# Updating the matrix states of samples 2 to 7 in the mLSTM layer on GpSimd, with scaled values and one addition per sample

## The chip, the cores and the metric

The kernel runs on one core of one Trainium2 chip. The metric is the device time of one execution in microseconds. One core has TensorE (PE, matrix products), VectorE (DVE), ScalarE (ACT), GpSimd (POOL) and SyncE (SP, which only issues DMAs here). Each engine runs its own instruction stream in order; semaphores tie the streams together. VectorE and ScalarE read and write SBUF and PSUM, GpSimd works on SBUF.

## The reference

One inference step of a two-layer recurrent decoder, for a prompt of 256 tokens and 8 samples of one token each (264 columns in all). Layer 1 is an mLSTM mixer followed by a top-2-of-8 mixture of experts. For a sample the mixer's state update is, for each of 4 heads, with a 128 x 256 matrix state:

```
C_new = w_c * C + k_scaled v^T          # C: (head, 128, 256), one per sample
x = LayerNorm(ALPHA * x + mix)          # after the mixer's output projection
logits = x @ w_router                   # 8 experts, the best two are taken
x = LayerNorm(ALPHA * x + moe(x))
```

`C_new` of every sample is an output of its own. Nothing later in the step reads it: the sample's output is worked out from the old state.

## The kernel before

Features lie on the 128 partitions and the 264 tokens along the free dimension. Every weight tile (128 x 1024 float32) is loaded by SyncE into a ring of four slots, rounded by ScalarE into `whi` (L1383, and L1858 in the mixture), and VectorE subtracts to get the rest `wlo` (L1949, and L2632 in the mixture); TensorE multiplies in three terms (L597 to L599). The order of all work is written out by hand, engine by engine.

The stretch of the change is the end of layer 1's mixer. TensorE's `out_projection` makes eight output tiles ("mix", k = 0 to 7), 24 matmuls each. VectorE takes each tile as it comes in `out_tile(2, k)`: it adds the residual (L2165 or L2180), with a base made for two tiles at once at k = 2, 4, 6 (L2173), and makes the `wlo` of the tile four further on for k < 4. At k = 5 and 6 it sums up for the mean (L2209, L2210, L2215) and for the squares (L2193, L2198, L2202, L2204). TensorE's last tile (k = 7) starts only when `based` says that the base of k = 6 is made (`open_square_sums`), because its sums reuse that bank; in its middle it also takes VectorE's partial sum (`dsum_ready`). Then `layernorm(2)` follows: VectorE centres (L2219) and scales (L2224) in pieces, ScalarE writes `X` (L1575), TensorE makes the router's logits and turns them for VectorE, which ranks the tokens from L2637 on.

Between these steps stands the state update. ScalarE first scales the old state of sample b by w_c (L1721, four instructions, then `kv_ready`). GpSimd has earlier loaded the sample's value row into all partitions, by DMA, into `vb1[b]` (L2864, 128 x 1024). VectorE's `new_sample_state(b, first, n)` then does for each head `Cs = vb1 * ki + Cs` (L2496, 128 x 256). It is called with half a sample each in k = 0 to 3 (samples 0 and 1), a whole sample each in k = 4, 5, 6 (samples 2, 3, 4), and three times after `layernorm(2)` (samples 5, 6, 7). After each sample `cnew_ready` rises. GpSimd waits for 8 of it and stores the state (`o_Cs`, 4 MB); ScalarE waits for it before it writes the turned tokens (`xtok`), since these lie where the value rows lay; VectorE's ranking, which writes to the same place, comes after it by program order.

The mixture of experts follows: 8 experts of 84 weight tiles each, about 1 ms, and then the last LayerNorm.

Of the kernel before, what the change touches and what calls it, by code (L numbers as in the profile page):

```python
# [28 lines left out]
ALU = mybir.AluOpType  # L29
# [5 lines left out]
KD = D // P  # L35
NP_ = 256
NS = 8
# [14 lines left out]
MH = 4  # L52
MDV = 256
# [11 lines left out]
NSPLIT = 4  # L65
# [11 lines left out]

SILU_AT = {W13_AT[_b] + (11 if _b < NBLK - 1 else 10): _b for _b in range(NBLK)}
TURNED_AT = {(W13_AT[_b + 1] + 3 if _b < NBLK - 1 else W2_AT[_b - 1] + 1) + NSPLIT: _b for _b in range(NBLK)}
TURN_BANK, SLOT_BANK, FIRST_SLOT_BANK = 6, 7, 5  # L80
GATHER_BANK = [7, 2]
SCATTER_BANK = [6, 7, 3, 2, 4, 5, 6, 7]
# [42 lines left out]
def bc(ap, shape):  # L125

    return ap.to_broadcast(list(shape))


def decoder_step(nc, A):  # L130

    ctx = ExitStack()
    with ctx:
# [7 lines left out]
        def in_arena(name, shape, dt, col):  # L141

            assert col + int(np.prod(shape[1:])) <= ARENA
            return nc.alloc_sbuf_tensor_at(name, shape, dt, offset=ARENA_AT + 4 * col)

        def sem(name):
            return ctx.enter_context(nc.semaphore(name))
# [21 lines left out]
        state = in_arena("state", [P, STATE], F32, ARENA - STATE)  # L169
# [22 lines left out]
        def region(cols, rows=P):  # L192
            a = cur[0]
            cur[0] += cols
            assert cur[0] <= ARENA - STATE, cur[0]
            return arena[0:rows, a:a + cols]
# [44 lines left out]
        def chunks(t):  # L241
# [25 lines left out]
        vb1 = [qkf[:, 0:D], qkf[:, D:2 * D], vtokf[:, 0:D], vtokf[:, D:2 * D], arena[:, DK_AT:DK_AT + D],  # L267
               arena[:, DK_AT + D:DK_AT + 2 * D], ogf[:, 0:D], ogf[:, D:2 * D]]
# [7 lines left out]
        ki = region(MH * NS).rearrange("p (h b) -> p h b", h=MH)  # L276
# [13 lines left out]
        Cs = state[:, 0:8192].rearrange("p (h b n) -> p h b n", h=MH, b=NS)  # L290
# [73 lines left out]
        vrow1_ready, vrow1_stored, vb1_loaded = sem("vrow1_ready"), sem("vrow1_stored"), [sem(f"vb1_loaded{b}") for b in range(NS)]  # L364
        qn_ready, kv_ready, cnew_ready = sem("qn_ready"), sem("kv_ready"), sem("cnew_ready")
# [15 lines left out]
        y_psum, yh_ready, yl_ready = sem("y_psum"), sem("yh_ready"), sem("yl_ready")  # L381
        lgT_ready, gt_ready, sc_psum, sc_added = sem("lgT_ready"), sem("gt_ready"), sem("sc_psum"), sem("sc_added")
        out_ready = sem("out_ready")
        stored0, stored1, stored = sem("stored0"), sem("stored1"), sem("stored")
        cp_stored = [sem(f"cp_stored{h}") for h in range(MH)]

# [977 lines left out]
        def _(act):  # L1364
# [519 lines left out]
            def expert(j, last=False):  # L1884
                nc.scalar.preload_act_table_set("silu_and_others")
                for g in range(AHEAD, GPJ):
                    round_granule(j, g)
                    if g in SILU_AT:
                        b = SILU_AT[g]
                        act.wait_ge(granule_used, j * GPJ + (W13_AT[b] + 8 + NSPLIT))  # L1890
                        A_(sE, bank[2 * (b % 2)], ACT.Silu).then_inc(silE_ready, 1)  # L1891
                    if g in TURNED_AT:
                        b = TURNED_AT[g]
                        act.wait_ge(t_psum, j * NBLK + (b + 1))
# [39 lines left out]
        def _(dve):  # L1934
# [9 lines left out]
            def rest_of_tiles(first, last):  # L1944

                for g in range(first, last):
                    load, part, _ = tiles[g]
                    dve.wait_ge(high_ready, g + 1)
                    V.tensor_tensor(wlo[:, g % NSPLIT, :], ring[:, load % RING, part * D:(part + 1) * D],  # L1949
                                    whi[:, g % NSPLIT, :].bitcast(F32), ALU.subtract).then_inc(low_ready, 1)  # L1950
# [212 lines left out]
            def residual(n, k):  # L2163

                V.scalar_tensor_tensor(out=R[:, k, :], in0=X[:, k, :], scalar=ALPHA, in1=see(dve, ("mix", n, k))[:, 0:N],  # L2165
                                       op0=ALU.mult, op1=ALU.add).then_inc(r_ready, 1)
                dve.wait_ge(r_ready, KD * n + k + 1)
                dve.nop().then_inc(freed(("mix", n, k)), 1)

            def base(n, k):  # L2170

                dve.wait_ge(shift_ready, n + 1)
                V.scalar_tensor_tensor(out=R[:, k:k + 2, :], in0=X[:, k:k + 2, :], scalar=ALPHA,  # L2173
                                       in1=bc(shift_bank(n)[:, 0:N].unsqueeze(1), [P, 2, N]),
                                       op0=ALU.mult, op1=ALU.subtract).then_inc(based, 1)

            def centred_residual(n, k):

                dve.wait_ge(based, 3 * n + k // 2)
                V.tensor_tensor(R[:, k, :], R[:, k, :], see(dve, ("mix", n, k))[:, 0:N], ALU.add).then_inc(r_ready, 1)  # L2180
                dve.wait_ge(r_ready, KD * n + k + 1)
                dve.nop().then_inc(freed(("mix", n, k)), 1)

            def centred_first(n):

                dve.wait_ge(shift_ready, n + 1)
                V.tensor_tensor(R[:, 0:2, :], R[:, 0:2, :], bc(shift_bank(n)[:, 0:N].unsqueeze(1), [P, 2, N]), ALU.subtract)\
                    .then_inc(shifted, 1)

            def first_squares(n):  # L2190

                dve.wait_ge(sq_ready, max(squares_at(n, k) for k in range(4)))
                own.settle(V.tensor_tensor(SQ[:, 0:2, :], SQ[:, 0:2, :], SQ[:, 2:4, :], ALU.add))  # L2193
# [12 lines left out]
            def sum_to_fifth(n):  # L2206

                dve.wait_ge(r_ready, KD * n + 6)
                own.settle(V.tensor_tensor(SQ[:, 6:8, :], R[:, 2:4, :], R[:, 4:6, :], ALU.add))  # L2209
                own.settle(V.tensor_tensor(SQ[:, 7, :], SQ[:, 6, :], SQ[:, 7, :], ALU.add))  # L2210

            def sum_to_sixth(n):

                dve.wait_ge(r_ready, KD * n + 7)
                V.tensor_tensor(SQ[:, 7, :], SQ[:, 7, :], R[:, 6, :], ALU.add).then_inc(dsum_ready, 1)  # L2215
# [55 lines left out]
            def out_tile(n, k, g=None, state=None):  # L2271

                if k < 2:
                    residual(n, k)
                else:
                    if k % 2 == 0:
                        base(n, k)
                    centred_residual(n, k)
                    if k == 3:
                        centred_first(n)  # L2280
                if g is not None:
                    rest_of_tiles(g, g + 1)
                if state is not None:
                    new_sample_state(*state)
                if k == 5:
                    sum_to_fifth(n)
                if k == 6:
                    sum_to_sixth(n)
                    first_squares(n)
                    own.settle(more_squares(n))  # L2290
                    last_squares(n)
# [199 lines left out]
            def new_sample_state(b, first, n):  # L2491

                dve.wait_ge(vb1_loaded[b], 16)
                dve.wait_ge(kv_ready, b + 1)
                for h in range(first, first + n):
                    own.start(V.scalar_tensor_tensor(out=Cs[:, h, b, :], in0=vb1[b][:, h * MDV:(h + 1) * MDV],  # L2496
                                                     scalar=ki[:, h, b:b + 1], in1=Cs[:, h, b, :], op0=ALU.mult, op1=ALU.add))
                if first + n == MH:
                    own.wait()
                    dve.nop().then_inc(cnew_ready, 1)  # L2500
# [116 lines left out]
            tile(23)  # L2617
            for k in range(NSPLIT):
                out_tile(2, k, g=TOUT1 + NSPLIT + k, state=(k // 2, 2 * (k % 2), 2))
            for k in range(NSPLIT, KD - 1):  # L2620
                out_tile(2, k, state=(k - 2, 0, MH))
            out_tile(2, 7)
            layernorm(2)
            for b in range(5, NS):
                new_sample_state(b, 0, MH)
            dve.wait_ge(x_ready, KD * 3)

            def rest_of_granule(j, g):
# [5 lines left out]

            wait_layer1_stored(dve)
            dve.wait_ge(token_ready, 4)
            own.start(V.memset(L, 0.0))  # L2637
            for t, (t0, n) in enumerate(TT):
                own.start(V.tensor_scalar(picked[:, t, 0:1], token[:, 0:1], float(t0 - N), None, ALU.add))
# [107 lines left out]
            def expert(j, last=False):  # L2747
# [3 lines left out]
                for g in range(AHEAD, GPJ):  # L2751
                    rest_of_granule(j, g)
                    if g in SILU_AT:
# [3 lines left out]
                                               op0=ALU.mult, op1=ALU.mult).then_inc(hb_ready, 1)  # L2757
                    if g in TURNED_AT:
                        b = TURNED_AT[g]
                        dve.wait_ge(hTh_ready, j * NBLK + (b + 1))  # L2760
# [48 lines left out]
        def _(pool):  # L2809
            Pv = nc.gpsimd  # L2810
# [46 lines left out]
            for b in range(NS):  # L2857
                if b == 2:
                    pool.wait_ge(psum_ready, J[("C", MH - 1)] + 1)
                if b == 6:  # L2860
                    pool.wait_ge(cout_ready, MH)
                    pool.dma_start(A["o_Cp"][:, MH - 1], Cout[:, (MH - 1) % 2, :]).then_inc(cp_stored[MH - 1], 16)
                    pool.wait_ge(xl_ready, 5 * KD)
                pool.dma_start(vb1[b], bc(vrows[b:b + 1], [P, D])).then_inc(vb1_loaded[b], 16)  # L2864
            pool.wait_ge(cnew_ready, NS)
            pool.dma_start(A["o_Cs"], state[:, 0:8192]).then_inc(stored, 16)

# [142 lines left out]
```

## Time and profile before

| | us |
|---|---|
| median of 3 runs | 1563.39 |
| lowest and highest of 3 | 1562.75, 1568.23 |
| span of the profiled execution | 1562.3 |

The profile is one execution. Its span is 1.1 us under the median of the runs and 0.4 us under the lowest run. Start times below are from the span's start. In the busy shares of the whole span TensorE stands at 97%, VectorE at 81%, ScalarE at 71% and GpSimd at 3%. A share says little of one stretch, so the views of single stretches count here: windows with the busy time of each engine, the chain of work that ended last, and the instructions of one engine in order of time. In such a row the first number is the start, the second the time, and the bracket tells how long the engine had been idle and who released it.

### The profile page before, as it was taken

The numbers are of one execution on the slowest core, as the hardware profiler recorded it, in microseconds if no ns is written. First come the engines' busy times: TensorE is split into PE (matmuls) and PEld (weight loads), VectorE is DVE, ScalarE is ACT, GpSimd is POOL, SyncE is SP. The second block draws the span as 40 slices with busy tenths as digits, with TensorE's granted clock in tenths as the row PEclk, the third lists the DMA queues.
The fourth block names the chain that finished last, engine by engine and source line by source line (L and its number), as shares of the span: only waits on it lengthen the run. The fifth ranks groups of instructions, "written<-read, shape, count | busy, mean of one in ns | idle before, by whom it ended". The sixth has DMA issues, their size and how long they took to land.

```text
span 1562.3 us, 24282 instructions
## 1 busy us (share of the span) xinstructions
PE 1516.0 (97%) x8520; PEld 1308.2 (84%) x8520; DVE 1266.8 (81%) x1537; ACT 1101.9 (71%) x1390; POOL 39.4 (3%) x56
## 2 busy tenths in 40 slices
PE   8998999999899899999999999999999999999996
PEld 8888899998788868888888888888888888888884
DVE  5634766666865779999999999999999999999895
ACT  6435644445755658788788788788788788788774
POOL 0000000000001000000000000000000000000000
PEclk9998999999999999999999999999999999999998
DMA  9441655673534449999999999999999999999990
GB/s 359 136 144 56 189 189 190 216 284 108 219 132 176 170 179 357 376 378 383 366 389 382 365 388 382 368 381 377 374 383 376 378 379 378 373 385 371 392 349 36
DMA packets 56340, 461.40 MB, mean 295 GB/s; under 512 B 7185, under 2 KB 7385, under 8 KB 24145
## 3 DMA queue, kind: packets, MB, share of 16 engines
q1 hardware_dynamic: 48672, 424.25, 70.3%
q0 software_dynamic: 5680, 26.91, 5.4%
q10 hardware_dynamic: 1920, 9.35, 1.5%
q8 instruction: 42, 0.69, 0.2%
q14 instruction: 26, 0.21, 0.0%
HBM read 446.19 MB, written 15.89 MB: 296 GB/s over the span
## 4 chain that ended last, share of the span: by engine, by line
PE 81%; issue 9%; DVE 5%; ACT 2%; DMA 1%; SPq 0%; POOL 0%; DVEq 0%; ACTq 0%; POOLq 0%
PE bank L597 24%; PE bank L599 24%; PE bank L598 24%; PE bank L1271 1%; DMA ysum<-yrow,sum_at 1%; DVE state L2496 1%; PE bank L592 1%; DVE wlo L1949 1%; PE bank L746 1%; PE bank L1234 1%; DVE arena L2353 0%; DMA m<-in_m 0%; PE bank L1243 0%; PE bank L743 0%; ACT X L1575 0%
## 5 line engine op out<-in xcount | busy, mean ns | idle before, releaser
L2632 DVE TENSOR_TENSOR wlo<-ring,whi 128x1024 fp32r<-128x1024 f32 x672 | 805.7, 1223 | 68.5 <-ACT whi L1858 30.6
L1858 ACT ACTIVATE whi<-ring 128x1024 fp32r<-128x1024 f32 x672 | 711.7, 1065 | 174.5 <-PE bank L599 165.6
L597 PE MATMUL bank<-whi,high 128*128 128x512 f32 x1344 | 532.5, 396 | 0.6 <-DVE low L2722 0.6
L599 PE MATMUL bank<-whi,low 128*128 128x512 f32 x1344 | 525.1, 391 | 0.0
L598 PE MATMUL bank<-wlo,high 128*128 128x512 f32 x1344 | 524.5, 390 | 0.0
L599 PEld LDWEIGHTS bank<-whi,low 128*128 128x128 f32 x1344 | 252.8, 188 | 53.7
L597 PEld LDWEIGHTS bank<-whi,high 128*128 128x128 f32 x1344 | 252.8, 188 | 52.8 <-DVE wlo L2632 1.4
L598 PEld LDWEIGHTS bank<-wlo,high 128*128 128x128 f32 x1344 | 253.2, 188 | 49.8
L597 PE MATMUL bank<-high,whi 128*128 128x264 f32 x928 | 272.0, 293 | 11.2 <-DVEq L2358 5.9
L598 PE MATMUL bank<-low,whi 128*128 128x264 f32 x928 | 266.5, 287 | 0.0
L599 PE MATMUL bank<-high,wlo 128*128 128x264 f32 x928 | 266.3, 287 | 0.0
L1949 DVE TENSOR_TENSOR wlo<-ring,whi 128x1024 fp32r<-128x1024 f32 x134 | 162.0, 1224 | 110.9 <-ACT whi L1383 105.4
L1383 ACT ACTIVATE whi<-ring 128x1024 fp32r<-128x1024 f32 x134 | 141.6, 1059 | 144.3 <-PE bank L599 135.2
L597 PEld LDWEIGHTS bank<-high,whi 128*128 128x128 f32 x928 | 178.2, 192 | 17.5 <-issue 8.4
L598 PEld LDWEIGHTS bank<-low,whi 128*128 128x128 f32 x928 | 178.3, 192 | 0.2
L599 PEld LDWEIGHTS bank<-high,wlo 128*128 128x128 f32 x928 | 177.5, 191 | 0.0
L1398 ACT ACTIVATE arena<-bank 128x264 f32<-128x264 f32 (+5 forms) x79 | 33.1, 434 | 44.3 <-PE bank L599 36.4
L2304 DVE TENSOR_TENSOR arena<-arena,bank 128x264 f32<-128x264 f32 x22 | 9.5, 430 | 40.0 <-PE bank L599 38.7
L2756 DVE SCALAR_TENSOR_TENSOR arena<-arena,bank 128x512 f32<-128x512 f32 x56 | 41.5, 741 | 0.0
L2761 DVE TENSOR_TENSOR low<-bank,high 128x512 fp32r<-128x512 f32 x56 | 38.2, 683 | 0.0
L1891 ACT ACTIVATE arena<-bank 128x512 f32<-128x512 f32 x56 | 32.6, 582 | 2.3 <-PE bank L599 2.3
L1271 PEld LDWEIGHTS bank<-con,arena 128*128 128x128 f32 x224 | 27.9, 141 | 7.0
(396 smaller groups left out, 1065.9 us busy)
## 6 DMA issues: line engine op xcount, KB each, us to landing
ring<-in_w_moe SPq DMA_DIRECT2D x224, 1536.0 KB, 8.7
ring<-in_w_in SPq DMA_DIRECT2D x24, 1024.0 KB, 5.0
ring<-in_w SPq DMA_DIRECT2D x22, 1024.0 KB, 4.8
ring<-in_w SPq DMA_DIRECT2D x7, 1536.0 KB, 7.5
ring<-in_w_out SPq DMA_DIRECT2D x4, 1536.0 KB, 6.8
state<-in_state ACTq DMA_DIRECT2D x1, 4096.0 KB, 14.7
arena<-vrows POOLq DMA_DIRECT2D x8, 512.0 KB, 5.5
o_Cs<-state POOLq DMA_DIRECT2D x1, 4096.0 KB, 12.4
```

The source lines that it names most:

```text
L597: pe.matmul(out, xh, wh, start=start, stop=False)
L598: pe.matmul(out, xh, wl, start=False, stop=False)
L599: return pe.matmul(out, xl, wh, start=False, stop=stop)
L1271: mm = pe.transpose(bank[TURN_BANK][:, i * P:(i + 1) * P], hb[:, i * P:(i + 1) * P], ident)
L1383: A_(whi[:, g % NSPLIT, :], ring[:, load % RING, part * D:(part + 1) * D], ACT.Copy).then_inc(high_ready, 1)
L1398: return A_(out, see(act, name)[0:rows, 0:n], func, **kw)
L1858: A_(whi[:, g % NSPLIT, :], ring[:, s % RING, (g % 3) * D:(g % 3 + 1) * D], ACT.Copy).then_inc(whi_ready, 1)
L1891: A_(sE, bank[2 * (b % 2)], ACT.Silu).then_inc(silE_ready, 1)
L1949: V.tensor_tensor(wlo[:, g % NSPLIT, :], ring[:, load % RING, part * D:(part + 1) * D], whi[:, g % NSPLIT, :].bitcast(F32), ALU.subtract). ...
L2632: V.tensor_tensor(wlo[:, g % NSPLIT, :], ring[:, s % RING, (g % 3) * D:(g % 3 + 1) * D], whi[:, g % NSPLIT, :].bitcast(F32), ALU.subtract) ...
L2756: V.scalar_tensor_tensor(out=hb, in0=sE, scalar=slot[:, 1:2], in1=bank[2 * (b % 2) + 1], op0=ALU.mult, op1=ALU.mult).then_inc(hb_ready, 1)
L2761: V.tensor_tensor(hTl[:, b % 2].rearrange("p f n -> p (f n)"), bank[TURN_BANK], hTh[:, b % 2].bitcast(F32).rearrange("p f n -> p (f n)"), ...
```

## The change

VectorE updates samples 0 and 1 as before. Samples 2 to 7 go to GpSimd, behind its last value load. It multiplies each head's values in place by `ki` (four instructions of 128 x 256), waits for its own four, and adds the whole 128 x 1024 to the state in one instruction. VectorE's ranking now waits for `cnew_ready` explicitly; ScalarE's wait and the store are as before.

```diff
+POOL_STATES = 2
...
-            for k in range(NSPLIT, KD - 1):
-                out_tile(2, k, state=(k - 2, 0, MH))
-            out_tile(2, 7)
+            for k in range(NSPLIT, KD):
+                out_tile(2, k)
             layernorm(2)
-            for b in range(5, NS):
-                new_sample_state(b, 0, MH)
             dve.wait_ge(x_ready, KD * 3)
...
             dve.wait_ge(token_ready, 4)
+            dve.wait_ge(cnew_ready, NS)
             own.start(V.memset(L, 0.0))
...
                 pool.dma_start(vb1[b], bc(vrows[b:b + 1], [P, D])).then_inc(vb1_loaded[b], 16)
+            for b in range(POOL_STATES, NS):
+                pool.wait_ge(vb1_loaded[b], 16)
+                pool.wait_ge(kv_ready, b + 1)
+                for h in range(MH):
+                    v = vb1[b][:, h * MDV:(h + 1) * MDV]
+                    Pv.tensor_scalar(v, v, ki[:, h, b:b + 1], None, ALU.mult).then_inc(vk_ready, 1)
+                pool.wait_ge(vk_ready, MH * (b - POOL_STATES + 1))
+                Pv.tensor_tensor(Cs[:, :, b, :], Cs[:, :, b, :], vb1[b].rearrange("p (h v) -> p h v", h=MH), ALU.add)\
+                    .then_inc(cnew_ready, 1)
             pool.wait_ge(cnew_ready, NS)
             pool.dma_start(A["o_Cs"], state[:, 0:8192]).then_inc(stored, 16)
```

VectorE's order at tiles k = 4 to 6, before. `arena` holds the value rows, `state` is `Cs`, `R` the residual sum, `SQ` the squares and partial sums.

```order
L2173 SCALAR_TENSOR_TENSOR R<-X,bank 128x528 [waits dve_own,shift_ready]
L2180 TENSOR_TENSOR R<-R,bank 128x264 [waits psum_ready,based]
L2496 SCALAR_TENSOR_TENSOR state<-arena,state 128x256 [waits r_ready,kv_ready,vb1_loaded2]
L2496 SCALAR_TENSOR_TENSOR state<-arena,state 128x256 x3
L2180 TENSOR_TENSOR R<-R,bank 128x264 [waits dve_own,psum_ready,based]
L2496 SCALAR_TENSOR_TENSOR state<-arena,state 128x256 [waits r_ready,kv_ready,vb1_loaded3]
L2496 SCALAR_TENSOR_TENSOR state<-arena,state 128x256 x3
L2209 TENSOR_TENSOR SQ<-R 128x528 [waits dve_own,r_ready]
L2210 TENSOR_TENSOR SQ<-SQ 128x264 [waits dve_own]
L2173 SCALAR_TENSOR_TENSOR R<-X,bank 128x528 [waits shift_ready,dve_own]
L2180 TENSOR_TENSOR R<-R,bank 128x264 [waits psum_ready,based]
```

The same place on VectorE in the changed kernel (its line numbers are two higher there):

```order
L2175 SCALAR_TENSOR_TENSOR R<-X,bank 128x528 [waits dve_own,shift_ready]
L2182 TENSOR_TENSOR R<-R,bank 128x264 [waits psum_ready,based]
L2182 TENSOR_TENSOR R<-R,bank 128x264 [waits r_ready,psum_ready,based]
L2211 TENSOR_TENSOR SQ<-R 128x528 [waits r_ready]
L2212 TENSOR_TENSOR SQ<-SQ 128x264 [waits dve_own]
L2175 SCALAR_TENSOR_TENSOR R<-X,bank 128x528 [waits shift_ready,dve_own]
L2182 TENSOR_TENSOR R<-R,bank 128x264 [waits psum_ready,based]
```

The eight updates of samples 2 and 3 between the residuals are gone, and the four of sample 4 behind the last row as well; the rest keeps its order.

GpSimd's order between the last value load and the store of the state, as a difference of the two kernels (two of the six samples are shown):

```order
 L2864 DMA arena<-vrows 128x1024
-L2866 DMA o_Cs<-state 128x8192 [waits cnew_ready]
...
+L2870 TENSOR_SCALAR arena<-arena 128x256 [waits kv_ready,vb1_loaded2]
+L2870 TENSOR_SCALAR arena<-arena 128x256 x3
+L2872 TENSOR_TENSOR state<-state,arena 128x4x256 [waits vk_ready]
+L2870 TENSOR_SCALAR arena<-arena 128x256 [waits kv_ready,vb1_loaded3]
+L2870 TENSOR_SCALAR arena<-arena 128x256 x3
+L2872 TENSOR_TENSOR state<-state,arena 128x4x256 [waits vk_ready]
...
+L2875 DMA o_Cs<-state 128x8192 [waits cnew_ready]
```

Thirty computing instructions now stand on GpSimd ahead of the store.

## Rows read from the trace of the kernel before

**Rows 1.** Windows: from:to, length, then busy us (instructions) by engine, clock, DMA share.

```profile
536.00:540.00 4.00, 0.56 (x5) 0.38 (x4) 3.75 (x8) 1.76 (x5) 0.00 (x0) 1.00 0.06 27
540.00:543.00 3.00, 3.00 (x17) 3.00 (x17) 2.27 (x7) 0.42 (x1) 0.00 (x0) 0.58 0.00 0
...
700.00:900.00 200.00, 200.00 (x912) 165.58 (x912) 186.13 (x187) 164.20 (x172) 5.33 (x4) 1.00 0.96 376
```

**Rows 2.** VectorE in order of time, output tiles 4 to 7.

```profile
531.99 0.70 DVE L2173 SCALAR_TENSOR_TENSOR R<-X,bank 128x528 f32<-128x528 f32 x1 [0.15 <-DVE state L2496]
532.73 0.43 DVE L2180 TENSOR_TENSOR R<-R,bank 128x264 f32<-128x264 f32 x1
533.38 1.67 DVE L2496 SCALAR_TENSOR_TENSOR state<-arena,state 128x256 f32<-128x256 f32 x4 [0.21 <-DVE R L2180]
...
538.93 0.70 DVE L2173 SCALAR_TENSOR_TENSOR R<-X,bank 128x528 f32<-128x528 f32 x1
539.67 0.43 DVE L2180 TENSOR_TENSOR R<-R,bank 128x264 f32<-128x264 f32 x1
...
545.15 0.42 DVE L2180 TENSOR_TENSOR R<-R,bank 128x264 f32<-128x264 f32 x1
```

**Rows 3.** TensorE in order of time: end of tile 6, start and end of tile 7.

```profile
536.12 0.28 PE L599 MATMUL bank<-high,wlo 128*128 128x264 f32 x1
539.84 0.36 PE L597 MATMUL bank<-high,whi 128*128 128x264 f32 x1 [3.44 <-issue]
...
544.71 0.28 PE L599 MATMUL bank<-high,wlo 128*128 128x264 f32 x1
```

**Rows 4.** VectorE in order of time, end of LayerNorm and start of the ranking.

```profile
552.67 0.71 DVE L2224 TENSOR_TENSOR R<-R,nm 128x528 f32<-128x528 f32 x1
553.29 1.67 DVE L2496 SCALAR_TENSOR_TENSOR state<-arena,state 128x256 f32<-128x256 f32 x4
555.17 1.67 DVE L2496 SCALAR_TENSOR_TENSOR state<-arena,state 128x256 f32<-128x256 f32 x4 [0.21 <-DVE state L2496]
557.06 1.68 DVE L2496 SCALAR_TENSOR_TENSOR state<-arena,state 128x256 f32<-128x256 f32 x4 [0.21 <-DVE state L2496]
559.22 0.08 DVE L2637 MEMSET arena<- 128x24 f32 x1 [0.48 <-DVE state L2496]
```

**Rows 5.** TensorE in order of time: the turned logits that the ranking reads.

```profile
556.13 0.31 PE L1202 MATMUL bank<-con,SQ 8*128 8x8 f32 x3
```

**Rows 6.** ScalarE in order of time: states of samples 2 and 7, squares, tokens.

```profile
523.08 1.70 ACT L1721 ACTIVATE state<-state,arena 128x256 f32<-128x256 f32 x4
...
536.07 1.69 ACT L1721 ACTIVATE state<-state,arena 128x256 f32<-128x256 f32 x4
...
558.99 1.09 ACT L1398 ACTIVATE arena<-bank 128x512 f32<-128x512 f32 x2 [3.40 <-DVEq L2500]
```

**Rows 7.** GpSimd by line and shape: two fills of SBUF.

```profile
L2811 POOL MEMSET whi<- 128x392 f32 x1 | 0.4, 424 | 0.3 <-POOLq L2985 0.3
L2817 POOL MEMSET part<- 128x128 f32 x1 | 0.2, 210 | 0.1
```

**Rows 8.** VectorE by line and shape, 512 to 567 us.

```profile
L2496 DVE SCALAR_TENSOR_TENSOR state<-arena,state 128x256 f32<-128x256 f32 x32 | 13.5, 480 | 1.1 <-DVE R L2180 0.6 <-DVE state L2496 0.4
L1949 DVE TENSOR_TENSOR wlo<-ring,whi 128x1024 fp32r<-128x1024 f32 x5 | 6.1, 1224 | 2.1 <-ACT whi L1383 1.9
...
L2219 DVE TENSOR_TENSOR R<-R,SQ 128x528 f32<-128x528 f32 x4 | 2.7, 702 | 0.1
...
L2224 DVE TENSOR_TENSOR R<-R,nm 128x528 f32<-128x528 f32 x3 | 2.1, 706 | 0.1
...
L2209 DVE TENSOR_TENSOR SQ<-R 128x528 f32<-128x528 f32 x1 | 0.7, 708 | 0.1
...
L2215 DVE TENSOR_TENSOR SQ<-SQ,R 128x264 f32<-128x264 f32 x1 | 0.4, 434 | 0.5 <-DVE state L2496 0.5
```

**Rows 9.** GpSimd in order of time: the last value loads and the state's store.

```profile
517.64 1.05 POOL L2864 DMA_DIRECT2D arena<-vrows  x2 [14.29 <-DVE low L1942]
559.09 0.54 POOL L2866 DMA_DIRECT2D o_Cs<-state  x1 [40.40 <-DVEq L2500]
```

More of the change, by code:

```diff
@@ L383, in decoder_step @@
         out_ready = sem("out_ready")
+        vk_ready = sem("vk_ready")
         stored0, stored1, stored = sem("stored0"), sem("stored1"), sem("stored")
```

## The prediction

> **What bounds the kernel now.** I read the windows first. From 700 to 900 us, as an example of the whole mixture, TensorE is busy 200.00 of 200 us at full clock, VectorE 186.13 [rows 1]. The mixture is TensorE's own and the change touches nothing in it, so whatever moves its start moves the end one for one. The change lies between 524 and 560 us, and there the same view shows the opposite: from 536 to 540 TensorE has 0.56 us of work and VectorE 3.75.
>
> The timelines say why. TensorE ends output tile 6 at 536.40 and starts tile 7 only at 539.84, after 3.44 us idle [rows 3]. What it needs is VectorE's base for tiles 6 and 7, from 538.93 to 539.63 [rows 2], and that base stands behind the updates of samples 2 and 3. Each of these is four instructions in 1.67 us with 0.21 us of waiting on either side [rows 2, 4]. Then the three updates of samples 5 to 7 stand between the end of the LayerNorm (553.29) and the ranking (559.22) [rows 4], while the turned logits that the ranking reads lie in PSUM from 556.44 [rows 5]. ScalarE too sat idle for 3.40 us until the updates were done [rows 6]. So VectorE is the bound of this stretch, and the state updates are on the path: a candidate for a real gain, though a small one against 1562 us.
>
> **What goes away on VectorE.** 24 of 32 instructions at 480 ns [rows 8], busy time of some 10 us in six groups of 1.67. Not all of that is path. I rebuild the path without them.
> - Tile 4's base starts at 531.99 and its residual ends at 533.16, as before. Tiles on TensorE are 24 matmuls at a distance of 0.12 us, 2.9 us; with tile 6 ending at 536.40 tile 5 ends at 533.5. Residual 5 then runs at 533.6, L2209 (0.71) and L2210 (0.43) follow, and the base of tile 6 (0.70) is ready at about 536.0, before tile 6 is.
> - So TensorE goes on with tile 7 at 536.4 in place of 539.84. It took from there to 544.99 [rows 3], 5.15 us, because the clock granted in 540 to 543 was 0.58 after the idle time [rows 1], which is the lower level for most of that window. Without the idle time I take 2.9 us and 0.5 for the two matmuls of sums in its middle: 539.8. VectorE's sums and ScalarE's squares are done by 538.8, since ScalarE's last state ends at 537.76 [rows 6] and one square of 0.42 stands behind it.
> - The last residual, at 545.15 before [rows 2], starts at 539.8: a shift of 5.3 us. The LayerNorm from there on has the same steps. It ends at 548.0 and the turned logits are there at 556.44 - 5.3 = 551.1.
> - Ranking starts at 551.3 in place of 559.22 if nothing else holds it. That is 8.0 us, of which 5.3 are from samples 2 to 4 and 2.7 from samples 5 to 7. It is the ceiling of the gain.
>
> **What is added on GpSimd.** 24 multiplications of 128 x 256 and 6 additions of 128 x 1024. The trace has no such instruction on GpSimd. The nearest rows are two fills, 392 columns in 424 ns and 128 in 210 ns [rows 7]: 0.81 ns a column and 106 ns fixed, for one stream of data that is written. Low end: all streams overlap, so 0.31 us and 0.94 us. High end: each stream read or written costs its 0.81 ns one after the other, two for the multiplication and three for the addition: 0.52 us and 2.6 us. GpSimd reads its operands in turn more likely than not, and hardly hides all of the writing; I take 0.42 and 2.2 us, nearer to the high end. With 0.3 us for two handoffs within a sample and between samples (0.21 us each on VectorE [rows 4]) a sample costs 4 x 0.42 + 2.2 + 0.3 = 4.2 us; the ends are 2.5 and 5.0.
>
> The Trainium skill (GPSIMD Engine Reference, section 3.1) gives 4497 ns for a float32 addition of 2048 columns; half of it, 2.25 us, would be an estimate for this addition, and the sum would stay as it is. No run here shows it yet.
>
> GpSimd is free from 518.69, when its last value load is issued [rows 9]. It starts with sample 2 when ScalarE has scaled it, 524.78 [rows 6], so at 524.9. Sample 7 is scaled at 537.76, before GpSimd gets there. Six samples take 25 us and end at 550.1; with 0.48 us from the last update to the ranking [rows 4] the ranking could start at 550.6. That is just under the 551.3 of the other path. At the high price it would be 555.4. The store of 4 MB, behind the sixth addition, moves with it and has no one waiting before the end of the kernel.
>
> **What the two do to each other.** The change lays 25 us of GpSimd's SBUF work beside a stretch in which VectorE is the bound. VectorE's instructions there are of two kinds: those with one operand in PSUM (L2173, L2180) and those with both in SBUF. The latter, from 524.9 to the end of the LayerNorm, are two of L1949 (2.4 us), the four updates of sample 1 (1.9), L2209 and L2210 (1.1), L2215, L2193, L2198, L2202 and L2204 (2.7), four of L2219 (2.8), three wide and two narrow of L2224 (3.0): 13.9 us in 22 instructions [rows 8]. No row shows any of them beside a reading instruction of GpSimd, since no computing instruction of GpSimd reads SBUF in this kernel. The cost can thus be nothing, and at most that the two never read at the same time. Then 25 + 13.9 = 38.9 us of work must go through from 524.9 on, ending at 563.8. Whichever engine is last decides: if GpSimd, the ranking starts at about 564.3; if VectorE, 3.3 us after it, at 567.1. Against 559.22 that is 5.1 to 7.9 us lost, in place of 8 won.
>
> The Trainium skill (SBUF — State Buffer, section "Who interferes with whom") speaks for this end: a VectorE instruction with two SBUF inputs and a GpSimd instruction that reads SBUF exclude each other, and the later one waits for the whole of the other. By it the six updates would not leave the path but come back as blocked instructions. No row of this trace shows it; the changed kernel will.
>
> I take the exclusive reading as the likelier of the two. The 25 us of added reading meet 22 instructions whose price was measured with the other engine silent, each of which may wait for an addition of 2.2 us, and VectorE has little idle time to absorb it. 22 waits of even a quarter of an addition are 12 us.
>
> **The forecast.** Ranking starts about 6 us later (middle of 5.1 and 7.9, less a little for VectorE's waits for TensorE and ScalarE, in which GpSimd gets on). From the profiled execution: 1562.3 + 6 = 1568.3, and with 1.1 us to the median 1569.4. I say 1569.
>
> **The rivals.**
> - Faster: the engines do not hinder each other. Ranking starts at 551.3, or at 555.4 at GpSimd's high price. Time 1563.4 - 8.0 = 1555.4, up to 1559.6. For it: the LayerNorm's chain has clear idle time of TensorE to win back. Against it: it needs both a GpSimd price under 4.3 us a sample and no contact at all to give the 8 us.
> - Slower: GpSimd's instructions cost more than three streams in series. From 4.2 us a sample its end rules the ranking even without contact; a sample may cost (559.22 - 0.48 - 524.9) / 6 = 5.6 us until nothing is won. With the exclusive reading as well, at 5.0 us a sample, 30 + 13.9 us end at 568.8 and the ranking starts at 569.3 or later: 10 us late, 1573.5.
> - Contact, but at low price: 15 + 13.9 us end at 553.8, VectorE last, ranking at about 557: 2 us won, 1561.
> - That the work only shifts: VectorE's ranking waits for GpSimd as long as it did for itself. It needs a sample price of 5.6 us without contact, or about 3.3 us with it (20 + 13.9 us, 558.8). Time 1563. It lies within the cases above.
>
> **How the numbers follow.** Exclusive reading at the taken price 0.45 (1567 to 1572), the same at the high price or above 0.17 (1572 to 1578), contact at a low price or partial 0.13 (1558 to 1565), no contact 0.25 (1555.4 to 1559.6). The range to hold 8 in 10 is 1555.5 to 1573.5. A measurement of this kernel can tell about 0.5% from no change, that is 7.8 us: 1555.6 and 1571.2. Faster by more than that needs the ceiling of the no-contact case: 0.12. Slower: the high-price case and a part of the first: 0.26. Within: 0.62.
>
> **What the changed profile would show.** (1) TensorE's 3.44 us idle before tile 7: gone if there is no contact; there in another shape if VectorE's L2209 to L2175 are held. (2) VectorE's two-SBUF instructions: 0.43, 0.70 and 1.22 us alone; starts or durations longer by up to 2 us under contact, with L2173 and L2180 at their old price. (3) GpSimd's rows: multiplications at 0.3 to 0.5, additions at 0.9 to 2.6 us. (4) The idle time before the ranking's first instruction: released by the logits at about 551, or by GpSimd. (5) The mixture from its first gather to the end keeps its length; if it doesn't, the one-for-one step is wrong. The forecast is wrong if (2) shows the old prices.

## The result and the profile after

| | before | after |
|---|---|---|
| median of 4 runs | 1563.76 us | 1579.43 us |
| lowest and highest | 1562.75, 1568.23 | 1573.44, 1581.21 |
| span of the profiled execution | 1562.3 us | 1578.8 us |

The ratio is 1.010 (95% interval 1.0082 to 1.0119): slower by about 16 us, beyond the range of the prediction, which ended at 1573.5.

GpSimd in order of time, after (start, us, engine, line, instruction, and idle time before it; L2870 are the multiplications, L2872 the additions):

```profile
524.34 4.71 POOL L2870 TENSOR_SCALAR arena<-arena 128x256 f32<-128x256 f32 x4 [6.33 <-ACTq L1725]
529.13 2.40 POOL L2872 TENSOR_TENSOR state<-state,arena 128x1024 f32<-128x1024 f32 x1
...
559.84 3.61 POOL L2870 TENSOR_SCALAR arena<-arena 128x256 f32<-128x256 f32 x4
563.54 2.34 POOL L2872 TENSOR_TENSOR state<-state,arena 128x1024 f32<-128x1024 f32 x1
```

An addition costs what was expected, 2.34 to 2.92 us. The multiplications cost 3.6 to 4.7 us for four. A sample takes 6.9 us on average, and the last is done at 565.88.

VectorE in order of time, after. The rows answer to [rows 2, 4]; line numbers are two higher before L2500.

```profile
529.37 3.25 DVE L1951 TENSOR_TENSOR wlo<-ring,whi 128x1024 fp32r<-128x1024 f32 x1
...
536.48 2.46 DVE L2212 TENSOR_TENSOR SQ<-SQ 128x264 f32<-128x264 f32 x1
538.97 0.70 DVE L2175 SCALAR_TENSOR_TENSOR R<-X,bank 128x528 f32<-128x528 f32 x1
...
545.15 0.43 DVE L2182 TENSOR_TENSOR R<-R,bank 128x264 f32<-128x264 f32 x1 [1.89 <-PE bank L601]
...
550.55 2.85 DVE L2221 TENSOR_TENSOR R<-R,SQ 128x528 f32<-128x528 f32 x1
...
566.05 0.08 DVE L2637 MEMSET arena<- 128x24 f32 x1 [10.31 <-POOL state L2872]
```

Three instructions with both operands in SBUF take 2.0 to 2.2 us more than their 1.22, 0.43 and 0.70 [rows 8]. Each lies on an addition: the first starts at 529.37, inside the addition of 529.13 to 531.53, and ends 1.1 us after that addition. The base of tile 6 (L2175) keeps its 0.70 us but comes 2 us late behind one of them, at 538.97 and thus as late as before. TensorE accordingly was idle for 4.16 us before tile 7, and the last residual stands at 545.15 in both kernels. Then VectorE waits 10.31 us for GpSimd's last addition, and the ranking starts at 566.05 against 559.22.

So in this execution it is GpSimd that sets the start of the ranking; VectorE's three holds had 10.31 us to spare. What GpSimd lost itself counts instead. Beside a silent VectorE (the last sample) it needs 3.61 us for four multiplications and 2.34 for an addition, 5.95 a sample and 35.7 for six. It took 41.5: its multiplications are 4.7 us above that price in sum and its additions 0.7, all in samples that lie beside VectorE's work. As an estimate, without these 5.4 us the ranking would have been late by less than a third of what it was.

The ranking is late by 6.8 us. The spans differ by 16.5. The rest lies behind the ranking, in the granted clock of TensorE (windows: from:to, length, busy us of PE, PEld, DVE, ACT and POOL with instructions, clock, DMA share, GB/s), after:

```profile
564.00:568.00 4.00, 0.30 (x1) 0.30 (x2) 1.71 (x19) 1.37 (x3) 2.48 (x2) 0.61 0.31 131
...
568.00:597.00 29.00, 29.00 (x104) 24.49 (x104) 11.65 (x39) 9.39 (x13) 0.00 (x0) 0.50 0.54 219
```

and before, the same stretch:

```profile
568.00:597.00 29.00, 28.43 (x133) 22.95 (x133) 20.45 (x23) 17.18 (x19) 0.00 (x0) 0.94 0.69 263
```

TensorE is busy in both. After the change it runs all 29 us at 0.50, the lower level of 1.2 GHz, and does 104 instructions in place of 133. Ahead of that it had been idle for 4.87 us, waiting for the ranking:

```profile
567.70 1.69 PE L620 MATMUL bank<-high 128*128 128x264 f32 x6 [4.87 <-DVE arena L2651]
```

To compare executions I cut each at three marks: TensorE's first matmul of the output projection after its last wait for `low` (L1942 before); VectorE's copy of the logits (L2642); and the mixture's first product on VectorE (L2756 before). The first mark lies between 512.8 and 517.4 in the profiled executions of this study. It stands ahead of the edited stretch, and I do not count its differences as an effect of the change. From the third mark to the end every kernel here takes 969.2 to 969.8 us. So the mixture keeps its length but for its beginning, and two lengths tell all:

| kernel | first tile to logits | logits to first product |
|---|---|---|
| before | 43.16 | 33.16 |
| after | 50.68 | 43.17 |

The change costs 7.5 us in the stretch that it edits and 10.0 us behind it. Both lengths are those of one execution, which took 1580.92 us; the other three runs of the changed kernel took 1573.44, 1577.93 and 1581.21, so the loss is not the same each time.

### The profile page after: what moved, and what is told of

Read it like the earlier page. It is cut to its first block, busy times and chain, and to the rows that moved or that the text cites. A ratio compares the mean times of both kernels' runs of the same rounds, so it can differ in the third digit from the quotient of the medians.

```text
span 1578.8 us, 24283 instructions
## 1 busy us (share of the span) xinstructions
PE 1528.1 (97%) x8520; PEld 1317.6 (83%) x8520; DVE 1265.1 (80%) x1513; ACT 1102.5 (70%) x1390; POOL 80.6 (5%) x86
## 4 chain that ended last, share of the span: by engine, by line
PE 80%; issue 9%; DVE 3%; POOL 3%; ACT 2%; DMA 1%; SPq 0%; ACTq 0%; DVEq 0%; POOLq 0%
PE bank L599 24%; PE bank L600 24%; PE bank L601 24%; POOL arena L2870 2%; PE bank L1273 1%; POOL state L2872 1%; PE bank L1236 1%; DMA ysum<-yrow,sum_at 1%; PE bank L594 1%; PE bank L748 1%; DVE wlo L1951 1%; ACT whi L1385 1%; DVE arena L2355 0%; DMA m<-in_m 0%; PE bank L1245 0%
## 5 line engine op out<-in xcount | busy, mean ns | idle before, releaser
L2756 DVE SCALAR_TENSOR_TENSOR arena<-arena,bank 128x512 f32<-128x512 f32 x56 | 41.6, 742 | 0.0
L2879 POOL DMA_INDIRECT arena<-xrows,row_at x7 | 7.5, 1067 | 561.9 <-DVE row_at L2702 486.3
```

What stands on the lines that cost most here:

```text
L2756: V.scalar_tensor_tensor(out=hb, in0=sE, scalar=slot[:, 1:2], in1=bank[2 * (b % 2) + 1], op0=ALU.mult, op1=ALU.mult).then_inc(hb_ready, 1)
```

## The experiments

### Is the loss behind the ranking one of the clock?

e1 fills TensorE's idle time in the changed kernel with products whose result is thrown away.

```diff
             out = job("rank")
-            spin(out[:, 0:N], 10, Xh[:, 0, 0:P], Xh[:, 1, :])
+            spin(out[:, 0:N], 55, Xh[:, 0, 0:P], Xh[:, 1, :])
             pe.wait_ge(route1, 1)
```

> The changed kernel with 55 in place of 10 idle-time products on TensorE before it waits for the ranking (45 more, 0.12 us each at full clock, 5.4 us, into the 4.87 us that TensorE was idle). Theory A (two losses): the ranking is 7 us late, and the other 10 us are lost behind it, where the granted clock stayed at 0.50 from 568 to 597 after the idle time. Then the ranking still starts near 566, the windows behind it show a clock near 1, and the time falls by 8 to 11 us, to about 1570. Theory B (the other 10 us come from what GpSimd's later store of 4 MB does to the loads of weights and rows): no change, 1578 to 1581.

Measured: 1568.62 us, ratio 1.0041 (1.001 to 1.0072) against 1.0100. The two lengths are 50.42 and 31.27. The late ranking stays, the loss behind it is gone. The window of e1 at the place where the changed kernel had 0.50:

```profile
568.00:597.00 29.00, 28.43 (x159) 23.88 (x158) 21.14 (x45) 19.11 (x22) 0.00 (x0) 1.00 0.74 290
```

e2 asks the same without GpSimd. It is the kernel before with a delay on VectorE:

```diff
             dve.wait_ge(token_ready, 4)
+            for _ in range(10):
+                own.settle(V.tensor_tensor(SQ[:, 4:6, :], SQ[:, 4:6, :], SQ[:, 6:8, :], ALU.add))
             own.start(V.memset(L, 0.0))
```

> The kernel before with ten VectorE additions of 128x528 (about 0.74 us each) in front of the ranking: no GpSimd work at all, only a ranking that starts 7.4 us later. Theory A: it costs more than the delay itself, as in the changed kernel: 1563.8 + 7.4 + about 9 = 1580, with a low clock for some 25 us behind the ranking. Theory B: 1563.8 + 7.4 = 1571.

Measured: 1577.2 us, ratio 1.0109 (1.008 to 1.0138). For a delay of 7.5 us (first length 50.69) that is 15 us by the medians and 17 by the ratio, whose interval reaches from 12.5 to 21.6. The profiled execution of e2, the fastest of its four, had a mild case: 36.18 us in the second length, which is 3.0 us lost, and a span of 1572.7; the other runs went up to 1582.7. In it TensorE had been idle for 8.70 us.

e9 is e2 with the idle time filled, 82 in place of 10 products at the place of e1's edit.

> e2 (the kernel before, ranking delayed by 7.4 us on VectorE) with 82 in place of 10 idle-time products on TensorE, 72 more at 0.12 us for the 8.70 us that TensorE was idle there. If a late ranking costs twice only through TensorE's clock, this has the delay alone: clock 1 behind the ranking, 1562 + 7.4 = 1569 to 1570, against 1577 in e2. If the second loss has another cause: 1575 to 1578.

Measured: 1570.34 us, ratio 1.0045 (1.0031 to 1.0059), that is 7.0 us for the delay, with 50.53 and 33.16 us: the delay alone. The windows of e2 and then of e9, 560 to 576:

```profile
560.00:576.00 16.00, 7.89 (x36) 7.89 (x37) 11.46 (x50) 7.43 (x10) 0.00 (x0) 0.55 0.79 330
```

```profile
560.00:576.00 16.00, 15.99 (x117) 15.22 (x116) 13.50 (x57) 7.44 (x10) 0.00 (x0) 0.89 0.80 331
```

With two kernels, each with and without filled idle time, the second loss goes with the idle time and neither with GpSimd nor with the later store. How large it is differs from one execution to the next, and idle time is not all that the clock answers to. In e9 TensorE's rows show no idle time from 555 to 584, and still one window there has a low clock:

```profile
572.00:576.00 4.00, 4.00 (x21) 3.55 (x20) 3.53 (x17) 3.22 (x4) 0.00 (x0) 0.57 0.18 54
```

e8 is the control for the products themselves: the kernel before with 22 in place of 10.

> The kernel before with 22 in place of 10 idle-time products on TensorE ahead of the ranking (12 more, 1.4 us, into the 1.32 us of idle time there). A control for e1: how much such products give where no one waits for GpSimd. The clock fell to 0.57 from 564 to 568 and to 0.60 to 0.83 from 576 to 582 in the kernel before. If that is due to the 1.32 us idle: clock 1 from 564 to 568, 1.5 to 3 us won, 1560 to 1562. If not: no difference.

Measured: 1561.74 us, ratio 0.9995 (0.9975 to 1.0014). In the profile the clock was 1.00 from 564 to 568 in place of 0.57, and the second length 31.66 in place of 33.16, but over ten runs nothing that can be told from no change. So the products give back what idle time takes; they are no gain by themselves.

### Which of GpSimd's instructions costs what in the stretch?

e3 leaves out the multiplications, e4 the additions.

```diff
-                for h in range(MH):
-                    v = vb1[b][:, h * MDV:(h + 1) * MDV]
-                    Pv.tensor_scalar(v, v, ki[:, h, b:b + 1], None, ALU.mult).then_inc(vk_ready, 1)
-                pool.wait_ge(vk_ready, MH * (b - POOL_STATES + 1))
```

> The changed kernel without the 24 multiplications on GpSimd (the states of samples 2 to 7 get unscaled values). Six additions of 2.4 us end GpSimd's work at about 541, so no one waits for it. If the multiplications' price is what failed in the forecast: the ranking starts at 551 to 553 and the time is 1555 to 1559, faster than before. If the sharing between the engines is what failed (additions hold VectorE for up to 2.4 us each): blocked VectorE instructions in tiles 4 to 7 push the ranking to 556 or later, and the time is 1561 or more.

Measured: 1564.05 us, ratio 1.0007 (0.9993 to 1.0021); lengths 44.53 and 32.88. GpSimd is done at 546.2 and nobody waits for it, and still nothing is won. VectorE in e3:

```profile
527.70 1.88 DVE L1951 TENSOR_TENSOR wlo<-ring,whi 128x1024 fp32r<-128x1024 f32 x1
529.50 5.15 DVE L2498 SCALAR_TENSOR_TENSOR state<-arena,state 128x256 f32<-128x256 f32 x2
534.58 0.42 DVE L2182 TENSOR_TENSOR R<-R,bank 128x264 f32<-128x264 f32 x1
...
539.89 1.43 DVE L2211 TENSOR_TENSOR SQ<-R 128x528 f32<-128x528 f32 x1
541.35 2.62 DVE L2212 TENSOR_TENSOR SQ<-SQ 128x264 f32<-128x264 f32 x1
544.01 0.70 DVE L2175 SCALAR_TENSOR_TENSOR R<-X,bank 128x528 f32<-128x528 f32 x1
...
545.32 1.17 DVE L2217 TENSOR_TENSOR SQ<-SQ,R 128x264 f32<-128x264 f32 x1
```

Two state updates in 5.15 us in place of 0.88: each lost its turn to one addition. Above their own prices the held rows lost 0.7, 4.3, 0.7, 2.2 and 0.7 us, 8.6 together, about the whole gain that was to be had. TensorE then was idle for 7.51 us before tile 7, and the ranking waited for the logits. The rows with one operand in PSUM have their old 0.42 and 0.70.

```diff
                 pool.wait_ge(vk_ready, MH * (b - POOL_STATES + 1))
-                Pv.tensor_tensor(Cs[:, :, b, :], Cs[:, :, b, :], vb1[b].rearrange("p (h v) -> p h v", h=MH), ALU.add)\
-                    .then_inc(cnew_ready, 1)
+                pool.nop().then_inc(cnew_ready, 1)
```

> The changed kernel without the six additions on GpSimd (the states of samples 2 to 7 are only scaled by w_c). If only the additions hold VectorE: no VectorE instruction of this stretch above its price of before by more than 0.3 us, multiplications at 0.90 us where VectorE is idle and 1.1 to 1.2 us beside it, GpSimd done at about 552, ranking at 552.5, time about 1557. If the multiplications hold it too: VectorE's two-SBUF instructions at 1.2 us and more, ranking at 555 or later, time 1560 or more.

Measured: 1556.06 us, ratio 0.9955 (0.9934 to 0.9976); lengths 37.05 and 32.98. Here the stretch is 6.1 us shorter than before. GpSimd multiplies all the time, and no VectorE row is longer than before by more than 0.27 us:

```profile
524.69 1.22 DVE L1951 TENSOR_TENSOR wlo<-ring,whi 128x1024 fp32r<-128x1024 f32 x1
525.83 1.10 DVE L2498 SCALAR_TENSOR_TENSOR state<-arena,state 128x256 f32<-128x256 f32 x2
...
533.04 0.43 DVE L2212 TENSOR_TENSOR SQ<-SQ 128x264 f32<-128x264 f32 x1
```

The multiplications themselves are longer beside VectorE's work. These are the first four, and the last four while VectorE is idle:

```profile
523.00 4.71 POOL L2870 TENSOR_SCALAR arena<-arena 128x256 f32<-128x256 f32 x4 [6.33 <-ACTq L1725]
...
547.25 3.62 POOL L2870 TENSOR_SCALAR arena<-arena 128x256 f32<-128x256 f32 x4 [0.27 <-POOL arena L2870]
```

So the additions hold VectorE. The multiplications make GpSimd late, by their own price and by what they lose beside VectorE. e12 divides the multiplication's price: one of 1024 columns a sample in place of four of 256, otherwise e4.

```diff
-                for h in range(MH):
-                    v = vb1[b][:, h * MDV:(h + 1) * MDV]
-                    Pv.tensor_scalar(v, v, ki[:, h, b:b + 1], None, ALU.mult).then_inc(vk_ready, 1)
+                Pv.tensor_scalar(vb1[b], vb1[b], ki[:, 0, b:b + 1], None, ALU.mult).then_inc(vk_ready, 1)
...
```

> e4 (multiplications only, no additions on GpSimd) with one multiplication of 128x1024 a sample, by the factor of head 0, in place of four of 128x256: the states of samples 2 to 7 are only scaled by w_c, as in e4. Measures how the 0.90 us of a multiplication divide. If it is a price a column (3.5 ns): 3.6 us each, GpSimd's end as in e4. If most is a fixed price an instruction: 1.3 to 2 us each, GpSimd follows ScalarE and is done at about 540, the ranking waits for the logits alone, some 1 to 2 us earlier than in e4 (37.05 us after TensorE's first output tile), 1553 to 1556.

Measured: 1554.8 us, ratio 0.9944 (0.9922 to 0.9967); the logits are copied 36.0 us after the first tile. GpSimd's shortest:

```profile
532.53 2.85 POOL L2868 TENSOR_SCALAR arena<-arena 128x1024 f32<-128x1024 f32 x1 [0.27 <-POOL arena L2868]
```

1024 columns in 2.85 us and 256 in 0.913 (the lowest of 24 in the changed kernel) make 2.5 ns a column and 0.27 us fixed. Neither expectation held exactly: it is mostly a price a column. And it held VectorE too, though briefly: two of its rows took 0.8 us more than their price, beside a multiplication of 2.85 us and one of 3.40, and both were done more than 1 us before the multiplication was.

### Does it depend on how many samples are moved?

e5 leaves samples 2 to 4 on VectorE as before and moves 5 to 7.

```diff
-POOL_STATES = 2
+POOL_STATES = 5
...
-            for k in range(NSPLIT, KD):
-                out_tile(2, k)
+            for k in range(NSPLIT, KD - 1):
+                out_tile(2, k, state=(k - 2, 0, MH))
+            out_tile(2, 7)
```

> The changed kernel with only samples 5 to 7 on GpSimd; samples 2 to 4 are updated on VectorE in tiles 4 to 6 as before. By the prices measured so far (4 x 0.90 to 1.2 us for the multiplications, 2.4 for the addition, 7 us a sample) GpSimd starts at 533.6, needs 21 us and ends at 555 to 557; VectorE's LayerNorm is held by one or two additions, 2 us each. Ranking near 558 against 559.2 before, time 1561 to 1565, no difference. If the cost of 16 us was set by something that does not go with the number of samples (a fixed cost of having GpSimd compute at all): 1572 or more.

Measured: 1564.83 us, ratio 1.0021 (1.0006 to 1.0037); lengths 46.44 and 34.08. Nobody waits for GpSimd, whose last addition ends at 549.48, but the updates that stayed on VectorE are the ones held:

```profile
532.78 3.98 DVE L2498 SCALAR_TENSOR_TENSOR state<-arena,state 128x256 f32<-128x256 f32 x4 [0.21 <-DVE R L2182]
...
539.70 4.01 DVE L2498 SCALAR_TENSOR_TENSOR state<-arena,state 128x256 f32<-128x256 f32 x4 [0.21 <-DVE R L2182]
```

They took 1.67 us before. The stretch is 3.3 us longer, and what is taken off the end of the LayerNorm does not make up for it.

### Can the wait be taken away, and the hold be made shorter?

In e6 GpSimd has samples 2 to 5 only, and sample 2's values lie elsewhere (their load waits for other work there), so that neither the tokens nor the ranking write over values still in use. ScalarE and VectorE wait for VectorE's own four samples alone.

```diff
-POOL_STATES = 2
+POOL_B, DVE_B = [2, 3, 4, 5], [0, 1, 6, 7]
...
-        vb1 = [qkf[:, 0:D], qkf[:, D:2 * D], vtokf[:, 0:D], vtokf[:, D:2 * D], arena[:, DK_AT:DK_AT + D],
...
+        VB2_AT, VB6_AT = cur[0], cur[0] + 1024
+        vb1 = [qkf[:, 0:D], qkf[:, D:2 * D], arena[:, VB2_AT:VB2_AT + D], vtokf[:, D:2 * D], arena[:, DK_AT:DK_AT + D],
...
-            act.wait_ge(cnew_ready, NS)
+            act.wait_ge(cnew_ready, len(DVE_B))
...
             layernorm(2)
+            for b in DVE_B[2:]:
+                new_sample_state(b, 0, MH)
...
-            dve.wait_ge(cnew_ready, NS)
...
-                    .then_inc(cnew_ready, 1)
+                    .then_inc(cpool_ready, 1)
```

> GpSimd updates samples 2 to 5 only; their value rows lie where neither the tokens nor the ranking write (sample 2's are moved), so ScalarE and VectorE wait only for VectorE's own four samples (0 and 1 in tiles 0 to 3, 6 and 7 behind the LayerNorm). Takes away the wait for GpSimd without taking away its work. If the wait was most of the loss: ranking at 552 to 556 (logits at 551, plus two to three VectorE instructions held by additions, 2 us each), clock as before, time 1556 to 1561. If the additions' hold on VectorE alone is as dear as the gain: ranking at 559 or later, 1563 or more.

Measured: 1562.94 us, ratio 0.9993 (0.9972 to 1.0014); lengths 43.96 and 31.79. The wait is gone, the ranking starts 0.8 us later than before all the same (against the first tile): three additions hold VectorE as in the changed kernel.

e7 is e6 with the addition in four instructions:

```diff
-                Pv.tensor_tensor(Cs[:, :, b, :], Cs[:, :, b, :], vb1[b].rearrange("p (h v) -> p h v", h=MH), ALU.add)
+                for h in range(MH):
+                    Pv.tensor_tensor(Cs[:, h, b, :], Cs[:, h, b, :], vb1[b][:, h * MDV:(h + 1) * MDV], ALU.add)
```

> As e6, but each addition on GpSimd is four instructions of 128x256 in place of one of 128x1024. If a VectorE instruction waits for the end of the one GpSimd instruction that reads, its longest hold falls from 2.4 to about 0.65 us and the ranking comes 2 to 4 us earlier than in e6: time 1554 to 1558. If VectorE waits for GpSimd's whole run of additions (as if one), the same as e6.

Measured: 1563.22 us, ratio 0.9997 (0.9978 to 1.0016); lengths 43.04 and 34.81. A part of the expectation held. The last residual came 26.39 us after the first tile in place of 29.34 in e6, so TensorE's tiles were hardly held. But more of VectorE's rows were held a little, and the LayerNorm and its two updates gave most of it back:

```profile
543.96 2.85 DVE L2227 TENSOR_TENSOR R<-R,nm 128x264 f32<-128x264 f32 x3
...
551.92 3.26 DVE L2499 SCALAR_TENSOR_TENSOR state<-arena,state 128x256 f32<-128x256 f32 x4 [0.21 <-DVE state L2499]
```

The expectation read the ranking's start of e7, 555.66, as 3.5 us early, since at that time I compared starts from the span's start; against the first tile it is level with the kernel before. The same error stands in the expectation of e10, which is e7 with 22 products.

> e7 (samples 2 to 5 on GpSimd, nobody waits, additions in pieces) with 22 in place of 10 idle-time products. In e7 the ranking started 3.5 us earlier than before, but the clock was 0.50 from 560 to 564 and 0.79 from 564 to 568, after 1.44 us idle. If that ate the gain: clock 1 there, time 1557 to 1560. If not: 1562 to 1563.

Measured: 1560.37 us, ratio 0.9986 (0.9975 to 0.9997); lengths 43.06 and 31.72, with a clock of 1.00 from 560 to 572. It is faster than the kernel before by 2 us, for which the clock behind the ranking answers in the profile and not the ranking's start. e8, the kernel before with the same 22 products, has the same two lengths within 0.12 us and an interval that overlaps this one, so no run shows that GpSimd has a part in these 2 us.

e11 gives sample 6 to GpSimd as well and leaves VectorE sample 7 behind the LayerNorm.

```diff
-POOL_B, DVE_B = [2, 3, 4, 5], [0, 1, 6, 7]
+POOL_B, DVE_B = [2, 3, 4, 5, 6], [0, 1, 7]
```

> e10 with sample 6 on GpSimd as well (its values moved to free columns), so VectorE has only sample 7 left behind the LayerNorm: 1.88 us less there (3.3 with the waits that e7 showed), but four more GpSimd additions, which now fall beside the ranking. If VectorE's own work is still last before the ranking: 1 to 2 us faster than e10. If the turned logits are last: the same as e10.

Measured: 1560.52 us, ratio 0.9975 (0.9959 to 0.9991). The first length fell to 40.35, with the logits last (0.81 us of waiting for them); the second rose to 35.41, with the clock at 0.50 from 576 to 580 in the profiled execution. Against e10 there is no difference that can be told. Both beat the kernel before, by 0.14 and 0.25%, which the prediction's bound of 0.5% would call no change, and e8's interval overlaps both.

## Why the prediction was wrong

**What bounds the kernel, and the one-for-one step.** The stretch was read rightly: VectorE's updates are on the path. e4, where their cost is taken away and VectorE is hardly held, wins 6.1 us in the stretch; e12 wins 7.1 of the 8.0 that the walk through the tiles gave as the ceiling. The last residual, forecast to come 5.3 us earlier, came 5.0 earlier in e4. The step that failed is "whatever moves its start moves the end one for one". Between a late ranking and the mixture's steady run lie 30 us in which TensorE's clock can be at its lower level after idle time. e2 and e9 price it: the same delay of 7.5 us costs 15 to 17 us with idle time and 7.0 without. In the changed kernel that was 10.0 of 17.5 us, and the sum had no term for it. With these 10.0 us the forecast of 1569 would have been 1579, but no row of the kernel before gives that size.

[rows 1] held a warning, 0.58 after 3.44 us of idle time; I used it for tile 7 and not for the end of the stretch. It was a weaker one than I took it for. e8 and e9 are the kernel before up to that place, TensorE was idle there for 3.46 and 3.43 us, and the clock from 540 to 543 was 1.00 in both. Tile 7 took 4.6 us there, with 0.7 us of waiting for VectorE's sum (L2215) in its middle, and the last residual came 28.8 us after the first tile, as in the kernel before. So the clock accounts for 0.6 of the 5.15 us of tile 7, not for most of what they have above 3.4, as the prediction has it, and for nothing of the residual's start; VectorE's sums, behind sample 4's update, do.

**GpSimd's price.** The addition was right: 2.2 taken, 2.34 alone. The Trainium skill (GPSIMD Engine Reference, section 3.1) gives 4497 ns for 2048 columns, and the estimate of 2.25 us made from it agrees with these rows. The multiplication is the mis-sized term: 0.42 taken, 0.52 the high end, 0.91 the lowest measured and 1.11 the mean of 24. The high end rested on fills, 0.81 ns a column for one stream, and took a second stream as all that could be added. The measured 2.5 ns a column is three times the fill. So a sample cost 6.9 us against 4.2, and 5.95 beside a silent VectorE: the rival's threshold, 5.6 us a sample with nothing won even without contact, was passed. That rival had the right mechanism, with GpSimd last and VectorE waiting for it, but its price stopped at 5.0 us.

**What the two do to each other.** The reading was right in kind: a two-SBUF instruction of VectorE that starts during an addition of GpSimd ends only after it, and instructions with a PSUM operand are untouched. The size was 6.2 us in three holds in the changed kernel and 8.6 us in e3, not the 13.9 us of all 22 instructions, because most of them fell beside a multiplication. In the changed kernel these 6.2 us were not on the path, since VectorE then waited 10.31 us for GpSimd; the contact cost what GpSimd lost, by the estimate above 5.4 of the 7.5 us. The forecast of the ranking, 5.1 to 7.9 us late, meets the measured 7.5 in part by luck: too low a price for GpSimd and too wide a collision made up for each other, 25 and 13.9 us in the sum against 35.7 and 5.4.

The Trainium skill's rule (SBUF — State Buffer, section "Who interferes with whom") has any GpSimd instruction that reads SBUF exclude a VectorE instruction with two SBUF inputs. The additions agree: the holds last to the end of the addition. The multiplications read SBUF too, and in e4 no VectorE row beside them lost more than 0.27 us, while single multiplications took up to 1.97 us in place of 0.91. In e12 two rows lost 0.8 us beside multiplications of 2.85 us and more, and ended before them. So there is contact with the multiplications too, but none that lasts for the whole instruction; there the measurement decides.

**The rivals and the range.** "Faster" fell with the contact, which e3 shows to cost about the whole gain by itself. "The work only shifts" has the result that e3, e6 and e7 had, 1563 to 1564 us, though there by VectorE's holds and not by a wait for GpSimd. The range ended at 1573.5 because the worst case combined both costs but priced a late ranking at its own length.

**The signs named.** The idle time before tile 7 stayed (4.16 us for 3.44), the two-SBUF rows were longer by 2 us, L2175 and L2182 kept their prices, the additions lay between 0.9 and 2.6 us but for one of 2.92, the multiplications did not lie between 0.3 and 0.5, and the ranking was released by GpSimd. "The mixture from its first gather to the end keeps its length" was named as the test of the one-for-one step, and it is the one that failed, in the mixture's beginning.

## What to carry to other kernels

When work is moved to another engine, price that engine by a row of the same kind of instruction or take a wide margin: here a fill told a third of a multiplication's price. Check also which operands the busy engine's instructions read at the same time, since additions on GpSimd beside two-SBUF instructions on VectorE gave back as much as the move had saved. And whenever a change makes TensorE wait, price what comes behind the wait by the clock that the rows show after idle time; filling the wait with idle products is a cheap test of it, and won 9 us back of the changed kernel's 16 here.

## What the runs showed of the hardware

- The clock after idle time: 4.87 us idle were followed by 29 us at 0.50 with TensorE busy throughout. In e2, 8.70 us idle were followed by 8 us at 0.50 and then a window at 0.67. In the kernel before, 1.32 us idle were followed by a window at 0.57 that was over in 4 us. At tile 7 the same code with 3.43 to 3.46 us idle had 0.58, 0.68, 1.00 and 1.00 from 540 to 543 in the kernel before, e2, e8 and e9. The cost of idle time is thus not in proportion to it, nor the same each time; what sets the length of the slow spell I cannot say from these runs.
- Additions on GpSimd: 0.73 us for 256 columns and 2.34 for 1024 with VectorE silent (the last samples of e11 and of the changed kernel), 2.1 ns a column and 0.2 fixed. A multiplication by a factor per partition costs more a column, 2.5 ns, though it reads one tensor less.
- The hold goes both ways. In e3 two additions took 5.57 us in place of 4.7, and the multiplications range from 0.913 to 1.887 us in the changed kernel. In the three holds of the changed kernel and in both state updates of e3 the addition had started first: 2.40 us from 529.13 against 3.25 from 529.37, for one. For the multiplications these rows show no such order.
